# A fused decoder layer on eight cores: the causal masks of the diagonal probabilities move from GpSimd to VectorE

**Trace summary.** One profiled execution on the slowest core, in us unless ns is written; L12 is line 12 of the kernel. 1 busy time (PEld: TensorE's weight loads), 2 busy tenths in 40 slices (PEclk: granted clock), 3 DMA queues, 4 the chain that ended last, 5 costly groups with the idle time before them and its releaser, 6 DMA issues.

```text
span 2075.1 us, 37770 instructions; the slowest of 8 cores (2066.8 to 2075.1 us)
## 1 busy us (share of the span) xinstructions
PE 1875.9 (90%) x13536; PEld 974.1 (47%) x13536; DVE 849.6 (41%) x1763; ACT 930.3 (45%) x1405; POOL 621.4 (30%) x941
## 2 busy tenths in 40 slices
PE   0888899778879999999778998999999999999998
PEld 0455455435445555555443444444444444444443
DVE  5466667575422345466665413222131312222111
ACT  3445555438779999987552222122121212121111
POOL 2345555441321324345464321020202111020202
PEclk9999999989999999999889999999999999999999
DMA  9856552240231164254439352020211102020201
GB/s 260 147 155 153 128 147 82 76 115 17 66 106 43 44 140 109 66 143 111 137 109 212 120 136 79 11 92 31 82 41 62 61 33 90 8 95 21 82 1 61
DMA packets 90542, 190.42 MB, mean 92 GB/s; under 512 B 7928, under 2 KB 38264, under 8 KB 90360
## 3 DMA queue, kind: packets, MB, share of 16 engines
q1 hardware_dynamic: 61448, 157.80, 23.4%
q0 software_dynamic: 28912, 30.21, 9.8%
HBM read 164.98 MB, written 51.12 MB: 104 GB/s over the span
## 4 chain that ended last, share of the span: by engine, by line
PE 74%; DVE 5%; ACT 5%; issue 5%; DMA 4%; POOL 4%; SPq 2%; POOLq 0%; DVEq 0%; ACTq 0%
PE bank L648 38%; PE bank L931 15%; PE bank L864 9%; PE bank L790 5%; PE bank L893 4%; ACT PT L944 3%; PE bank L654 3%; SPq L1886 2%; DMA waf<-w_ada 1%; DMA yg<-wout 1%; DMA wst<-wq 1%; DVE yst L1409 1%; DMA yg_scr<-yn 1%; POOL gs L1591 1%; DMA xt<-x 1%
## 5 line engine op out<-in xcount | busy, mean ns | idle before, releaser
L944 ACT ACTIVATE PT<-bank 128x1024 bf16<-128x1024 f32 x528 | 511.2, 1022 | 93.0 <-PE bank L864 81.4
L864 PE MATMUL bank<-Q,KT 96*128 96x512 bf16 (+3 forms) x1152 | 323.9, 370 | 26.6 <-ACT PT L944 18.2
L648 PE MATMUL bank<-h2T,Wg 128*128 128x512 bf16 x1408 | 336.7, 382 | 1.4 <-DVE h2T L1169 1.4
L648 PE MATMUL bank<-h2T,Wu 128*128 128x512 bf16 x1408 | 333.3, 380 | 0.0
L944 ACT ACTIVATE sgt<-bank 128x512 bf16<-128x512 f32 x176 | 105.1, 597 | 471.8 <-PE bank L648 471.8
L931 PE MATMUL bank<-Wd,h1T 128*128 128x512 bf16 x1408 | 305.2, 379 | 0.0
L1164 DVE TENSOR_TENSOR h1T<-bank,sgt 128x512 bf16<-128x512 f32 x176 | 121.6, 691 | 419.4 <-PE bank L648 414.2
L648 PE MATMUL bank<-W,hT 128*128 128x512 bf16 (+2 forms) x1280 | 266.6, 357 | 26.0 <-ACT cqn L944 24.2
L893 PEld LDWEIGHTS bank<-V,PT 128*128 128x128 bf16 x4224 | 201.4, 98 | 142.2 <-issue 37.3
L893 PE MATMUL bank<-V,PT 128*128 128x65 bf16 x4224 | 219.4, 195 | 21.9 <-POOL PT L1591 15.0
L648 PEld LDWEIGHTS bank<-h2T,Wu 128*128 128x128 bf16 x1408 | 138.1, 98 | 167.2 <-issue 2.0
(11 more groups left out here) (170 smaller groups left out, 1877.2 us busy)
## 6 DMA issues: line engine op xcount, KB each, us to landing
xt<-x SPq DMA_DIRECT2D x64, 512.0 KB, 4.4
xf<-x_scr SPq DMA_DIRECT2D x60, 512.0 KB, 3.2
x_scr<-xt SPq DMA_DIRECT2D x32, 512.0 KB, 3.0
out<-xf SPq DMA_DIRECT2D x32, 512.0 KB, 2.7
waf<-w_ada SPq DMA_DIRECT2D x4, 2048.0 KB, 20.8
wadab<-w_ada POOLq DMA_DIRECT2D x8, 1024.0 KB, 16.1
yg_scr<-yn SPq DMA_DIRECT2D x32, 256.0 KB, 3.2
yg<-yg_scr SPq DMA_DIRECT2D x32, 256.0 KB, 3.9
```

Source lines behind the costliest of these rows:

```text
L648: x = pe.e.matmul(out, lhsT=l, rhs=r, start=i == 0, stop=i == len(lst) - 1)
L864: x = pe.e.matmul(ps[2 * (k % 2) + b][:, o:o + 512 - c0], lhsT=m.KT[t][0:96, h * 512 + (kb % 4) * 128:h * 512 + (kb % 4 + 1) * 128], rhs=m ...
L944: return a.e.activation(out=out, in_=in_, func=func, **kw)
```

**Old kernel.**

- time, median of 3 runs: 2080.42 us (2078.8 to 2355.43)
- profiled execution, its own time: 2076.62 us
- its span: 2075.1 us (cores 2066.8 to 2075.1 us)
- granted clock, by core: 0.974 to 0.978
- PE busy: 1875.9 us, 90%
- ACT busy: 930.3 us, 45%
- DVE busy: 849.6 us, 41%
- POOL busy: 621.4 us, 30%
- exponentials (ACT, 128x1024): 528, 1022 ns each, 511.2 us
- masks (POOL): 160, 602 ns each, 94.5 us

**Computes.**

```python
MLA_HEADS = 8; MLA_NOPE_DIM = 64; MLA_ROPE_DIM = 32; MLA_V_DIM = 64; SEQ = 4096; BATCH = 8
def block(args):
    q_blk, start = args
    s = jnp.einsum('bhqd,bhkd->bhqk', q_blk, kt, preferred_element_type=jnp.float32) * scale
    q_idx = start + jnp.arange(Q_BLOCK)
    s = jnp.where(k_idx[None, :] <= q_idx[:, None], s, -jnp.inf)
    p = jax.nn.softmax(s, axis=-1).astype(vt.dtype)
    return jnp.einsum('bhqk,bhkd->bhqd', p, vt)
...
y_mla = rmsnorm(mla_group(cq, ckv, kpe, positions, ...), mla_out_norm[l])
y_ret = retention_group(rq, rk, rv, rg, positions, ret_gn_gain[l])
mix = jnp.concatenate([y_mla, y_ret], axis=-1) @ w_out[l]
x = x + g1 * rmsnorm(mix, post_norm_mix[l])
h = rmsnorm(x, pre_norm_ffn[l]) * (1.0 + sc2) + sh2
f = (jax.nn.silu(h @ w_gate[l]) * (h @ w_up[l])) @ w_down[l]
x = x + g2 * rmsnorm(f, post_norm_ffn[l])
```

**Modification.** The loop over the diagonal tiles is taken out of GpSimd's program and put, with the same views and the same product, into VectorE's. There it stands one item later: in its turn k VectorE first normalises the heads that item k-3 ended, then waits for the exponential of item k-1 and masks that item, then does the pieces of item k. The semaphore that TensorE waits for (`masked`) keeps its meaning. GpSimd's program then has no wait for the exponentials.

```diff
--- before.py
+++ after.py
@@ -1474,6 +1474,18 @@
                 x = ts(m.h2T[si % 2][:, c * 512:(c + 1) * 512], pb[b][:, q * 512:(q + 1) * 512], m.a2[:, c:c + 1], ALU.mult, m.sh2[:, c:c + 1], ALU.add)
             x.then_inc(*S.dve_took.tick(*p))
 
+    def causal(k):
+
+        si, units, now = P.items[k]
+        v.wait_ge(S.exps, k)
+        pt = m.PT[k % NPT]
+        for b, u in enumerate(units):
+            dg = [o for h, kb, o, c0 in u if kb >= 4 * ORDER[si]]
+            if dg:
+                w = bcast(pt[:, b * 512 + dg[0]:b * 512 + dg[0] + 1], [[dg[-1] - dg[0], len(dg)], [1, 128]])
+                x = tt(w, w, bcast(m.trib, [[0, len(dg)], [1, 128]]), ALU.mult)
+        x.then_inc(*S.masked.tick(k))
+
     def scale2(si, j, src):
         n = 4 * si + j
         v.wait_ge(S.pool_did, "xst2", si, j)
@@ -1544,6 +1556,8 @@
                 own(v.e.reciprocal(out=m.rd[n % 4][:, 0:4], in_=o3[:, :, 64]), "rd", n)
                 tt(m.ym[si % 2].rearrange("p (j n) -> p j n", j=4)[:, :, h * 64:(h + 1) * 64], o3[:, :, 0:64], bcast(m.rd[n % 4], [[1, 4], [0, 64]]),
                    ALU.mult).then_inc(*S.normed.tick(n))
+        if 0 < k <= len(pend) and P.masks[k - 1]:
+            causal(k - 1)
         if k < len(pend):
             for n in done:
                 gain_shift(n)
@@ -1787,16 +1801,6 @@
         piece(p)
     done = []
     for k, (si, units, now) in enumerate(P.items):
-        if P.masks[k]:
-            g.wait_ge(S.exps, k)
-            pt = m.PT[k % NPT]
-            x = None
-            for b, u in enumerate(units):
-                dg = [o for h, kb, o, c0 in u if kb >= 4 * ORDER[si]]
-                if dg:
-                    w = bcast(pt[:, b * 512 + dg[0]:b * 512 + dg[0] + 1], [[dg[-1] - dg[0], len(dg)], [1, 128]])
-                    x = tt(w, w, bcast(m.trib, [[0, len(dg)], [1, 128]]), ALU.mult)
-            x.then_inc(*S.masked.tick(k))
         for n in done:
             gated(n)
         done = []
```

**Outcome.** New time over old: 1.0034, so close to no change.

The changed kernel takes 2085.74 us (median; 2083.34 to 2088.62), against 2080.42 us before: a ratio of 1.0034, with a 95% interval of 1.002 to 1.0049. By the ratio it is slower by about 7 us, a small difference but outside the noise. Times in this document are medians over all executions of a kernel; some executions had a lower granted clock and took some 3% or more longer, and the ratios, which decide what is called faster, leave those out and compare with the kernel before as it ran beside.

What follows compares the result with a forecast made beforehand. TensorE, busy for nearly all of the attention stage, was taken as the bound, with little of GpSimd's removed work bounding it. Sum: 2080 - 11 - 4 + 7 = 2072 us, with 2056 to 2090 us 8 times in 10.

Steps and rivals of the forecast that it cites:

- GpSimd's late masks around the first blocks: Attention stage: of TensorE's 15.0 us of waits that a masked tile ended, 12.9 before 640 us, 11 us would go.
- The reason given: Before 640 us, GpSimd's queue also holds the retention's work of the last superblock; 12.9 us of TensorE's waits lie there.
- GpSimd's other products coming sooner in the late blocks: Late attention blocks: what else GpSimd delays through VectorE (the norm's scales, the rope's sums) may give some 4 us back.
- A product takes VectorE 250 to 300 ns: Attention stage: 160 products added to VectorE at 250 to 300 ns each, some 45 us, most of it in slack.
- VectorE's new work costs 7 us: Where VectorE releases TensorE last: two or three products per burst at block changes, plus a wait for the previous exponential; 7 us.
- the places named: Places where VectorE releases TensorE last, such as `ygb` and `ym`, 13.9 us after 900 us.
- The way to the other side: Masked items: VectorE's evacuations wait for the exponential, TensorE starves; 0.2 us on some 130, 26 us, 2106 us; slower over 2%: 0.04.

**Why the prediction was wrong.**

The attention works through query blocks 6, 7, 5, 4, 3, 2, 1, 0 in this order. The main cause: in blocks 5 to 2 the masks become late for TensorE, because VectorE reaches them later in its queue and is then held up in them while GpSimd's additions read SBUF. These four blocks take 22.2 us longer (309.6 us against 287.4), 14.9 us of it through TensorE's wait for masks, and that outweighs the 12.2 us that the change gains in the first two blocks. With the masks of only the first two blocks on VectorE these four took 288.1 us, and the kernel took 2066 us. With GpSimd's residual additions narrowed from 512 to 16 columns, the distance between masks on VectorE and masks on GpSimd in those blocks fell from 22.2 to 5.8 us.

The prediction was a gain of 8 us, to 2072 us; the kernel got slower by about 7 us, to 2086 us. The measured time lies inside the range given (2056 to 2090 us), and the direction was wrong. With the measured terms the sum is -12.2 + 22.2 = +10.0 us; the spans of the profiled executions differ by 9.3 us, and the times by about 7. Term by term:

1. *GpSimd's late masks around the first blocks are worth 11 us.* The size is right: blocks 6 and 7 got 12.2 us shorter. The reason given, the retention's work in GpSimd's queue, is not what the trace shows: in the three longest of TensorE's waits for masks there (6.70, 2.51 and 1.71 us, of 12.9 us) the mask stood behind GpSimd's preparation of the output weights, which waited for its loads.

2. *4 us more from GpSimd's other products coming sooner in the late blocks.* Nothing of it was seen. GpSimd now waits for VectorE most of the time, and no block after the second got shorter by more than 0.3 us; the last two, taken together, changed from 88.5 to 88.8 us. With no masks on any engine the last two took 82.5 us, so a few us lay there, but the change, masks included, did not get them.

3. *A product takes VectorE 250 to 300 ns, 45 us in all.* Right for a product alone: 257 ns on average where GpSimd does nothing. But in the changed kernel's slowest core 49 of the 160 overlap GpSimd's work and take 768 ns on average, up to 1.37 us, so that VectorE is busy 62.3 us with them. The estimate took a duration for an undisturbed engine, although both inputs of the product lie in SBUF and GpSimd's 1.27 us additions run all through these blocks. That it is GpSimd's reads was shown by replacing the additions with memsets, which only write: masks with nothing but memsets beside them took 218 ns (128 wide) and 286 ns (256 wide), as with GpSimd idle (221 and 286 ns). The Trainium skill says the same ("SBUF — State Buffer", "SBUF: two separate sides"): VectorE and GpSimd share a port pair, one of them holds it for a whole instruction, and a VectorE instruction with two SBUF inputs contends for it only with a GpSimd instruction that reads SBUF. The trace agrees: of the 28 masks on each core that began while an addition (1.27 us alone) ran, 26 ended 0.08 to 0.16 us after its end, having taken up to 1.37 us in place of 0.22 or 0.29, and beside memsets they kept their time.

4. *VectorE's new work costs 7 us, through the places where VectorE already released TensorE last.* This is the step that failed. In place of 7 us, blocks 5 to 2 took 22.2 us longer, and not at the places named: the waits behind VectorE's `ygb` and `ym` late in the stage, 13.9 us before, are 10.9 us now. The sum looked only at waits that existed already and left out the wait that the change itself moves: TensorE needs the mask three items after the scores, and ScalarE takes an item's exponential every microsecond or so, so by estimate a mask has some 1.6 us from the end of its exponential: the next exponential, 1.02 us, and then 0.6 us of scores. (Measured in the kernel before: 1.49 us at the least, 1.7 in the median of blocks 5 and 4, 2.3 in block 2.) On GpSimd it was done 1.0 to 1.2 us after it, with little to spare. On VectorE it stands one turn later in the program, behind scalings and statistics of 0.7 us each, and its own stretched time is added: on average it is done 1.0, 1.7, 2.1 and 2.5 us after the exponential in blocks 5, 4, 3 and 2. TensorE's waits for masks there rose from 0.8 to 21.5 us. With products of the same size that nobody reads, at the same place, and no mask for TensorE to wait for, VectorE spent as long (62.4 us) and the four blocks took 294.7 us, so 14.9 of the 22.2 us come through TensorE's wait for the mask. Whether an earlier place in VectorE's program would have kept the masks in time was not tried.

5. *The way to the other side: VectorE's evacuations are held back by the wait for the exponential, 0.2 us on each masked item.* The direction was right and the mechanism wrong. With the waits alone, and no products on any engine, the four blocks took 284.7 us, less than the 287.4 us of before: the wait costs nothing there. The products that nobody reads cost 10.0 us above that (with a wait of VectorE for its own products in it), so that VectorE's other work is held back by the time in the products, a smaller part. (The masked items are 120, not "some 130".)

Late masks and GpSimd's additions are not two separate losses to be added: standing still beside an addition makes the mask late, and lateness is what TensorE feels. Of the 22.2 us, 16.4 go away when GpSimd's additions are narrowed; the 5.8 us left are the mask's place, behind VectorE's other work, and that work behind the mask. How these 5.8 us divide was not measured; TensorE still waited 9.0 us for masks there, in place of 21.5. The run with memsets did not hold GpSimd's time equal (0.7 us for a half row in place of 1.27), so a share for GpSimd's shorter time isn't excluded; but the cut to 16 columns changed nothing in these blocks of the kernel before (287.5 against 287.4 us), and the masks' durations themselves changed with what GpSimd did.

**What to carry to other kernels.**

Before work is moved to an engine with more free time, ask how long the result may take from its input's end to its use, and what stands in that engine's queue at that moment; a mean busy share of a half to two thirds says nothing on either. For an instruction of VectorE with two SBUF inputs, take its duration once alone and once beside GpSimd's reads: here the worst case, 1.37 us in place of 0.22 or 0.29, was what was left of GpSimd's addition (up to 1.22 us) and 0.15 us more. Lateness by itself is not a loss either: in block 1 the masks came 4.0 us after their exponentials (1.4 before) and the block took only 0.6 us longer, for TensorE began that work 4.1 us after them already before. A placement need not be the same for the whole kernel: the masks on VectorE where GpSimd waits for loads, and on GpSimd where VectorE is full, gave 2066 us, better than either (a ratio of 0.9893 to the kernel before, with an interval of 0.9798 to 0.9989).

**What was not expected of the hardware.**

A bf16 product of VectorE of 128 x 128 or 128 x 256, both inputs in SBUF, takes 0.22 or 0.29 us alone and up to 1.37 us while GpSimd adds 512 columns of f32 (1.27 us); if it begins during the addition, it ends 0.08 to 0.16 us after the addition does. Beside GpSimd's memsets it keeps its time (218 and 286 ns). The traces suggest that the hold works the other way too, though no run was made for it: GpSimd's 128 x 512 additions of the attention stage took 1482 ns on average with the masks on VectorE and 1402 ns before (1265 ns where VectorE was idle beside them), and in the kernel before two masks of 128 x 128 on GpSimd took 1.92 us while VectorE scaled `mo`, and 1.05 us where VectorE was idle.
